# mLSTM chunk loop: the normalised chunk kept in bfloat16, and the next scores issued behind the key and value products

## The edit

ScalarE's `norm` writes its result as bfloat16 into the first half of each head's float32 row of `hs`, and TensorE transposes these bfloat16 values with a bfloat16 identity into bank 3 read as bfloat16. VectorE reads the transposes as bfloat16 and writes its result in float32 as before. On TensorE the key and value products of chunk c+2 are issued ahead of the scores of chunk c+1 instead of behind them, and ScalarE evicts the keys ahead of the scores.

```diff
@@ the stage's buffers
         hsb = [sbuf(es, "hs%d" % i, [128, 4, 128], F32) for i in range(3)]
+        hnb = [t[:].rearrange("p h d -> p (h d)").bitcast(BF16).rearrange("p (h d) -> p h d", d=256)[:, :, 0:128] for t in hsb]
@@ TensorE, back(c)
+                o = ps[3][:].bitcast(BF16)
                 for h in range(4):
-                    t = pe.transpose(out=ps[3][:, h * 128:(h + 1) * 128], in_=hsb[c % 3][:, h, :], identity=ident)
+                    t = pe.transpose(out=o[:, h * 128:(h + 1) * 128], in_=hnb[c % 3][:, h, :], identity=ident_bf[:])
@@ TensorE, the loop
+                if c < NT - 2:
+                    front_kv(c + 2)
                 if c + 1 < NT:
                     scores(c + 1)
                 if c < NT - 2:
-                    front_kv(c + 2)
                     front_gate(c + 2)
@@ ScalarE, norm(c)
-                    act.activation(out=hsb[c % 3][:, h, :], in_=hsb[c % 3][:, h, :], func=AF.Identity,
+                    act.activation(out=hnb[c % 3][:, h, :], in_=hsb[c % 3][:, h, :], func=AF.Identity,
@@ ScalarE, the loop
+                if c < NT - 2:
+                    front_keys(c + 2)
                 if c + 1 < NT:
                     raw_scores(c + 1)
-                if c < NT - 2:
-                    front_keys(c + 2)
@@ VectorE, back(c)
-                    s = dve.scalar_tensor_tensor(out=hsb[c % 3][:, h, :], in0=ps[3][:, h * 128:(h + 1) * 128],
+                    s = dve.scalar_tensor_tensor(out=hsb[c % 3][:, h, :], in0=ps[3][:].bitcast(BF16)[:, h * 128:(h + 1) * 128],
```

## The computation

```python
def step(carry, inp):                       # one chunk of 128 tokens
    C, n, m = carry
    ...
    s_qk = jnp.einsum('bhtk,bhsk->bhts', qb, kb) * jnp.exp(d - m_t[..., None])
    num = (jnp.einsum('bhts,bhsv->bhtv', s_qk, vb)
           + inter[..., None] * jnp.einsum('bhvk,bhtk->bhtv', C, qb))
    den = jnp.sum(s_qk, axis=-1) + inter * jnp.einsum('bhk,bhtk->bht', n, qb)
    h = num / jnp.maximum(jnp.abs(den), jnp.exp(-m_t))[..., None]
    C_new = decay[..., None, None] * C + jnp.einsum('bhs,bhsv,bhsk->bhvk', wa, vb, kb)
    ...
h_t = jax.nn.sigmoid(o_m) * h_t
y_m = head_layernorm(h_t, mnorm_g)          # over the 128 columns of each head
y_m = (y_m + skip_m * x_cv) * jax.nn.silu(z_m)
```

## Where the time went without the edit

| | |
|---|---|
| median of 3 runs | 1509.02 us (1505.15 to 1509.83) |
| profiled execution | 1505.27 us, its span 1503.7 us |
| TensorE matmul busy over the span | 1355.2 us (90%) |
| VectorE, ScalarE, GpSimd busy over the span | 766.3, 925.7, 315.4 us |
| stretch 260 to 280 us, in the chunk loop | PE 17.97, DVE 16.47, ACT 16.89, POOL 16.09 of 20 us |
| stretch 320 to 340 us, with weight loads | PE 16.51, DVE 20.00, ACT 15.50, POOL 17.46 of 20 us |
| granted TensorE clock in both stretches | 1.00 |

### One profiled run, no edit

One profiled execution on the slowest core, in us unless ns is written; L12 is line 12 of the kernel. 1 busy time (PEld: TensorE's weight loads), 2 busy tenths in 40 slices (PEclk: granted clock), 3 DMA queues, 4 the chain that ended last, 5 costly groups with the idle time before them and its releaser, 6 DMA issues. The chain is left out here.

```text
span 1503.7 us, 34653 instructions; the slowest of 8 cores (1492.9 to 1503.7 us)
## 1 busy us (share of the span) xinstructions
PE 1355.2 (90%) x11307; PEld 778.3 (52%) x11464; DVE 766.3 (51%) x2190; ACT 925.7 (62%) x1583; POOL 315.4 (21%) x464
## 2 busy tenths in 40 slices
PE   3899799986799999899998999989997899999997
PEld 2555455554455565555555555645554444445543
DVE  3554488897363332633326333264332655666664
ACT  3553588876167777576775767757695544454452
POOL 6641288888000010000010000010002000000000
PEclk9999899998899999999999999999998999999999
DMA  9950000040000003000030000030004514333323
GB/s 208 237 172 24 1 2 2 9 43 9 1 2 2 2 2 30 1 2 2 2 30 2 2 2 2 2 29 2 2 2 51 105 57 126 121 119 125 127 85 112
DMA packets 72571, 69.66 MB, mean 46 GB/s; under 512 B 30288, under 2 KB 64208, under 8 KB 72400
## 3 DMA queue, kind: packets, MB, share of 16 engines
q1 hardware_dynamic: 39120, 52.34, 10.8%
q0 software_dynamic: 33280, 15.10, 8.8%
HBM read 65.75 MB, written 16.78 MB: 55 GB/s over the span
## 5 line engine op out<-in xcount | busy, mean ns | idle before, releaser
L1107 ACT ACTIVATE pt<-psw 128x1024 bf16<-128x1024 f32 (+1 forms) x576 | 510.3, 963 | 179.7 <-PE psw L1045 176.9
L1062 PE MATMUL psw<-V,pt 128*128 128x129 bf16 x4224 | 344.4, 223 | 11.8 <-DVE osb L1160 6.2
L1062 PEld LDWEIGHTS psw<-V,pt 128*128 128x128 bf16 x4224 | 242.7, 98 | 136.8 <-issue 131.6
L1045 PE MATMUL psw<-qd,shared 64*128 64x512 bf16 (+3 forms) x1152 | 215.1, 368 | 6.4 <-ACT pt L1107 2.6
L997 POOL TENSOR_TENSOR dsm<-dsm,dmhalf 128x4 f32<-128x4 f32 x32 | 32.3, 1011 | 725.7 <-DVE dsm L1187 725.7
L1023 PE MATMUL psw<-hT,shared 128*128 128x512 bf16 x688 | 167.1, 381 | 16.5 <-POOL V L994 6.5
L369 PE MATMUL psw<-hT,wm_bf 128*128 128x512 bf16 x489 | 119.7, 385 | 6.6 <-DMA wm_bf<-w_in 3.1
L1348 PE MATMUL psw<-hT,shared 128*128 128x512 bf16 x484 | 117.8, 386 | 4.2 <-PEq L938 1.7
L1023 PEld LDWEIGHTS psw<-hT,shared 128*128 128x128 bf16 x768 | 71.2, 98 | 82.9 <-issue 14.6
L1045 PEld LDWEIGHTS psw<-qd,shared 64*128 64x128 bf16 x1152 | 59.5, 92 | 97.8 <-issue 51.0
L1217 DVE TENSOR_TENSOR pt<-pt,mask_bf 128x256 bf16<-128x256 bf16 x128 | 37.0, 289 | 103.2 <-ACT pt L1107 102.5
(11 more groups left out here) (202 smaller groups left out, 2050.5 us busy)
## 6 DMA issues: line engine op xcount, KB each, us to landing
hT<-x SPq DMA_DIRECT2D x32, 512.0 KB, 5.9
out<-hT SPq DMA_DIRECT2D x32, 512.0 KB, 3.3
shared<-w_in POOLq DMA_DIRECT2D x24, 256.0 KB, 7.2
kT<-x SPq DMA_DIRECT2D x9, 512.0 KB, 6.5
zs<-x SPq DMA_DIRECT2D x8, 512.0 KB, 6.8
scr<-x SPq DMA_DIRECT2D x8, 512.0 KB, 7.2
vc<-x SPq DMA_DIRECT2D x7, 512.0 KB, 7.4
shared<-w_kv POOLq DMA_DIRECT2D x8, 256.0 KB, 8.7
```

The costliest lines, as they stand in the source:

```text
L1045: x = pe.matmul(pair(s)[:, m, f:512], lhsT=keys(h, kb * 128, 128)[r, :], rhs=qdb[(8 * h + g) % NQ][r, f:512], start=True, stop=True, skip_ ...
L1062: x = pe.matmul(ps[4 + a // 3][:, (a % 3) * 129:(a % 3 + 1) * 129], lhsT=ptb[s % NP][:, m, t * 128:(t + 1) * 128], rhs=V1b[h % 2][:, kb, : ...
L1107: act.activation(out=ptb[s % NP][:, :, f:512], in_=pair(s)[:, :, f:512], func=AF.Exp).then_inc(d_exp, 1)
```

## Measured

Run time stayed within half a per cent, down by 0.46%.

The changed kernel takes 1500.95 us (median of 6 runs) against 1507.45 us for the kernel before, measured with it. The ratio is 0.9954, with a 95% interval from 0.9934 to 0.9974: about 6.9 us less, between 3.9 and 9.9 us. The ratio leaves out runs in which one die had a lower granted clock, and the medians do not, which is why the medians lie only 6.5 us apart.

The account below looks back on a forecast made before the run. A loop of VectorE and GpSimd was to stop plain chunks of the mLSTM loop at about 5.75 us; some 21 at 0.4 us give 8.4 us, so 1509 falls to 1500.5 us, range 1494 to 1506 us.

Parts of the forecast that it names:

- this idle time: TensorE's wait before the scores at each chunk's head, 0.43 us; eight key and value products, about 0.4 us, would fill it.
- The transposes: On TensorE, bfloat16 transposes were to cost about 0.38 us instead of 0.60 and issue faster: 0.2 to 0.5 us less a chunk.
- the step that failed: In plain chunks, VectorE's small operation held by GpSimd, then norm scale and gate product, leave 0.4 us to give: about 5.75 us.
- The chunks with a weight load: About eight chunks where GpSimd issues weight loads and VectorE's small operation takes 2.48 us; TensorE isn't setting the pace, almost no gain.
- The sum: Some 21 plain chunks at 0.4 us give 8.4 us, later stages untouched: 1509 less 8.4 is about 1500.5 us.
- The way to the other side: Scores arriving later on ScalarE delay mask, skip product and VectorE's small operation 0.3 us in 30 chunks: about 1518 us, little chance.

## Review

### Why the prediction was right on the time and wrong on what stops the gain

**The cause of the 6.9 us.** In a plain chunk of the loop TensorE had stood idle for about 0.43 us before the scores, until VectorE had read the transposes out of the shared PSUM bank. The change puts the key and value products there, and the plain chunk falls from 6.17 to 5.8 us. With the two orders alone, and float32 transposes, the loop was already 7.4 us shorter of the 8.4 us that the whole change gives (185.07 and 184.12 us, from 192.50), and the kernel took 1500.69 us, no more than the 1500.95 us with both. The prediction expected the products to fill this idle time, and it held: the wait, summed over the loop, fell from 17.9 to 4.4 us.

**The transposes.** The forecast was 0.2 to 0.5 us less a chunk from bfloat16. With this part alone the chunk took 5.95 us, 0.22 us less: the low end. On top of the new orders it takes nothing off most plain chunks (5.8 us with and without it), since both parts shorten the same loop, through the shared bank, and the change as a whole is stopped by another.

**What stops it: the step that failed.** The prediction named a loop of VectorE and GpSimd: VectorE's small square of the denominator ends only with GpSimd's skip product, then comes GpSimd's norm scale, then its next gate product. It put the floor there, at about 5.75 us. The number was near by luck, the engines were the wrong ones. With that operation left out of the changed kernel, a plain chunk still took 5.78 us. With half of the state's carry on ScalarE left out (its copy to bfloat16 for the next chunk) it took about 5.55 us, and with a delay of 0.23 us on ScalarE (scores evicted ahead of the keys, as before) 6.02 us. So the floor of the changed kernel is a loop of ScalarE and TensorE: evictions of the query product, the keys and the scores, norm, carry, then `attend`, `update` and the next query product, 5.81 us in its trace. This could be read from the profile of before, where ScalarE was busy 16.89 of 20 us, more than VectorE or GpSimd, and stood idle twice a chunk (start, us, engine, line; idle before in brackets):

```profile
279.32 0.60 ACT L619 ACTIVATE wm_bf<-psw 128x512 bf16<-128x512 f32 x1 [0.56 <-PE psw L377]
...
280.18 0.59 ACT L656 CAST scr<-psw 128x512 bf16<-128x512 f32 x1 [0.27 <-PE psw L409]
```

The first time it waited for the query product, which is part of the loop; the second time for the late scores. The scores' eviction began 0.86 us after the query's, where without a gap it is 0.49 us. Without these 0.37 us the same loop takes 6.17 - 0.37 = 5.80 us, which is where the changed kernel stops. The prediction never summed that loop. What comes next, at about 5.55 us, is open: the loop over the shared bank and the wait of the gate projection for the query's eviction both fit, and the small operation doesn't (5.58 us with it left out too).

**The chunks with a weight load.** The forecast was almost nothing there, and it was nothing: 6.87 us on average before and after. There the small operation does matter. It lasts 2.46 us, and without it such a chunk takes 6.35 instead of 6.84 us, so about a fifth of its time is paid. The Trainium skill's page "SBUF — State Buffer", section "Who interferes with whom", says that a VectorE instruction with two SBUF inputs contends with a GpSimd instruction that reads SBUF, and that the order of issue, not the shape, decides which of them blocks. The trace agrees: the instruction reads two SBUF inputs of four elements a row, comes second, and ends within 0.04 us of the end of GpSimd's skip product.

**The sum.** It was 21 plain chunks at 0.4 us, 8.4 us. Measured in the loop: 5.9 us over 16 chunks (0.37 us each) and 2.5 us over the last seven, 8.4 us in all; the kernel as a whole gained 6.9 us, with 3.9 to 9.9 us as the interval. That 1500.5 us came within 0.5 us of 1500.95 us is in part luck: it was counted down from 1509.02 us, the median of three runs, and the kernel before took 1507.45 us when it was measured with the change.

**The way to the other side.** The prediction feared that keys ahead of scores on ScalarE would delay the mask. GpSimd's mask does wait 0.21 to 0.24 us a chunk for the scores. It costs nothing, as GpSimd isn't what sets the chunk, and with the old order on ScalarE the chunk is 0.23 us longer, and the mask waits no less. So this reordering belongs to the gain rather than to the risk.

### What to carry to other kernels

When a change removes a wait from a loop over several engines, sum every closed loop of the trace of before, each engine's gapless run included, and not only the one that shows a strange instruction: the gain ends at the longest of them. Two parts of a change that shorten the same loop don't add up, so each has to be priced with the other in place. When work is moved on one engine, the engine that evicts it should take its results in the order in which they now arrive.

### What the runs showed of the hardware

In the stretch with weight loads, VectorE's operation on four elements a row took 2.46 us. In the same loop it took 0.14 us where no GpSimd product ran beside it (at 371.51 us), and 0.51 to 0.87 us in the plain chunks, where it began during the skip product and ended with it. In the weight-load chunk from 314.80 us it started during the gate product (314.80 to 315.97), GpSimd ran two more products behind that one with no gap (the mask and the skip product), and VectorE's operation ended with the last of them, not at either boundary. It isn't always held so long. Near the end of the loop, in the kernel after, it started during the mask and ended with it, although the skip product followed at once:

```profile
364.94 1.15 POOL L336 TENSOR_TENSOR scr<-scr,mask_bf 128x512 bf16<-128x512 bf16 x1
365.73 0.38 DVE L871 SCALAR_TENSOR_TENSOR sm<-sm 128x4 f32<-128x4 f32 x1
366.05 1.04 POOL L304 TENSOR_TENSOR shared<-shared,part 128x512 bf16<-128x512 bf16 x1
```

What decides between the two is not shown.
